# A two-network float32 kernel on one core: a new opening, products behind a postponed norm that wait for less, and splits placed between tiles

### What does this kernel compute?

```python
def mod_norm(x, m, i, g):
    return rms_norm(x, g) * (1 + m[:, 3 * i + 1, None]) + m[:, 3 * i, None]

def ffn_sublayer(x, m, i, g, w1, w2):
    return x + HALF_STEP * m[:, 3 * i + 2, None] * swiglu(mod_norm(x, m, i, g), w1, w2)

# first stack, for l in range(2):
m = (jax.nn.silu(c) @ w_mod[l] + b_mod[l]).reshape(B, 9, 1024)
mc = (jax.nn.silu(c_ctx) @ w_mod[l] + b_mod[l]).reshape(1, 9, 1024)
x = ffn_sublayer(x, m, 0, ...)          # 1024 -> 2 * 2816 -> 1024
xc = ffn_sublayer(xc, mc, 0, ...)
# mod_norm, u = h @ w_in, a convolution, a pooling and an attention mixer, @ w_out, residual
# a second ffn_sublayer (in the last layer for x alone)
x = rms_norm(x, final_g)

# second stack, for layer in range(2):
h = rmsnorm(x, norm_mix); proj = h @ w_in        # three attentions and gates
x = x + merged @ w_out
h = rmsnorm(x, norm_ffn)
u = causal_depthwise_conv(h @ w_up, conv_w, conv_b)
u_a, u_v = jnp.split(u, 2, axis=-1)
x = x + (jax.nn.silu(u_a) * u_v) @ w_down
```

### What was edited?

Opening: the tokens are loaded first, in four pieces with a semaphore each, and the small vectors' loads go to ScalarE's queue. Sums of squares are taken over the token rows by ScalarE alone, with an accumulating output. The quads come in the order scale, shift, the fourth one behind the first unit's weights. VectorE multiplies by scale and norm factor at once and makes `H_lo`; ScalarE adds the shift while it makes `H_hi`; the splits of the first three units stand between these. GpSimd's loads of the bias table come after the first norm's vectors are ready. Behind a postponed norm the joint units run one behind the other, each waiting for its own weights and bank. Units of `conv_glu` after the first step wait for their own bank. Before the 256-column store of the last layer, splits and two evictions are set between the tiles of stream 1.

```diff
+FIRST_QUADS = (2, 3, 0, 1)
...
         def sp_tokens():
-            for p0, tile, n, ap in row_pieces:
-                if tile > 0:
-                    sp.dma_start(rows_in[p0:p0 + n, tile, :], ap).then_inc(s_rows, 16)
-            sp.dma_start(tokens_in[:, 0:2, :], x.rearrange("b (t p) d -> p (b t) d", p=P)).then_inc(s_tok, 16)
-            sp.dma_start(tokens_in[:, 2:4, :], ctx.rearrange("b (t p) d -> p (b t) d", p=P)).then_inc(s_tok, 16)
-            for q in range(3):
+            for tb in range(4):
+                src = (x if tb < 2 else ctx).rearrange("b (t p) d -> p (b t) d", p=P)
+                sp.dma_start(tokens_in[:, tb:tb + 1, :], src[:, tb % 2:tb % 2 + 1, :]).then_inc(s_tok[tb], 16)
+            for j in range(3):
                 for half in range(2):
-                    sp.dma_start(quad_first[q][:, 4 * half:4 * half + 4, :], quad_weights(q, 0, half)) \
-                      .then_inc(quad_first_in[q][half], 16)
+                    sp.dma_start(quad_first[j][:, 4 * half:4 * half + 4, :], quad_weights(FIRST_QUADS[j], 0, half)) \
+                      .then_inc(quad_first_in[j][half], 16)
...
-                    if u == 2 and ph.start == 0 and first:
+                    if u == 0 and ph.start == 0 and first:
...
         @blk.scalar
+        for p0, tile, n, ap in row_pieces:
+            if tile > 0:
+                act.dma_start(rows_in[p0:p0 + n, tile, :], ap).then_inc(s_rows, 16)
...
-            for f in range(KD):
-                act.wait_ge(init_copy, f + n_row_tiles + 1)
-                square(0, f, X[:, f, :])
+            for tb in range(4):
+                act.wait_ge(s_tok[tb], 16)
+                at_least(act, tok_sq, tb)
+                act.activation(sq[:, :, :].rearrange("p a t -> p (a t)"), tokens_in[:, tb, :], ACT.Square,
+                               accum_out=row_sum[:, tb:tb + 1]).then_inc(stat_done if tb == 3 else tok_sq, 1)
...
                 for k in range(KD):
                     high_half(nm, 1, k)
+                    if k in (1, 4) and nm["next"].width == S:
+                        split_ahead(nm["next"], 1 if k == 1 else 2, 0)
                 return
-            if nm["kind"] == "mod":
+            if nm["kind"] == "first":
+                first_split(0)
+                first_split(1)
+                act.wait_ge(mod_ready, 1)
+                for k in range(KD):
+                    act.wait_ge(n_mul, nm["a0"] + k + 1)
+                    for s in range(2):
+                        ins = act.activation(H_hi[:, k, s * S:s * S + S], T1[:, k, s * S:s * S + S], ACT.Identity,
+                                             bias=modv[:, 0, 0, k, s:s + 1])
+                    ins.then_inc(h_hi_done, 1)
+                    if k == 1:
+                        first_split(2)
...
         @blk.vector
+        def first_norm(nm):
+            quad_to_rows(0)
+            quad_sums(0, FIRST_QUADS[0])
+            quad_to_rows(1)
+            quad_sums(1, FIRST_QUADS[1])
+            first_scale()
+            dve.wait_ge(rstd_spread, 1)
+            for k in range(KD):
+                if k == 4:
+                    quad_to_rows(2)
+                    quad_sums(2, FIRST_QUADS[2])
+                for s in range(2):
+                    cols = slice(s * S, s * S + S)
+                    ins = dve.scalar_tensor_tensor(T1[:, k, cols], X[:, k, cols], modv[:, 0, 1, k, s:s + 1], STAT[:, cols],
+                                                   ALU.mult, ALU.mult)
+                ins.then_inc(n_mul, 1)
+            quad_to_rows(3)
+            first_split(0)
+            quad_sums(3, FIRST_QUADS[3])
+            dve.wait_ge(quad_summed, 4)
+            for s in range(2):
+                ins = dve.tensor_tensor(modv[:, 0, 0, :, s], modv[:, 0, 0, :, s], vec("b_mod", 0, KD), ALU.add)
+            ins.then_inc(mod_ready, 1)
+            first_split(1)
+            dve.wait_ge(mod_ready, 1)
+            for k in range(KD):
+                dve.wait_ge(h_hi_done, k + 1)
+                for s in range(2):
+                    cols = slice(s * S, s * S + S)
+                    ins = dve.scalar_tensor_tensor(H_lo[:, k, cols], T1[:, k, cols], modv[:, 0, 0, k, s:s + 1],
+                                                   H_hi[:, k, cols].bitcast(F32), ALU.add, ALU.subtract)
+                ins.then_inc(h_lo_done, 1)
+                if k == 2:
+                    first_split(2)
...
+        def scaled_store(ph, u):
+            t = ph.start + u
+            dve.wait_ge(acc_done, t + 1)
+            dve.tensor_scalar(U[:, ph.more["f0"] + u, 0:ph.width], bank[t % 4][:, 0:ph.width], SCALE, None, ALU.mult) \
+               .then_inc(acc_free, 1)
...
                     if k >= 2:
                         low_half(nm, 1, k - 2)
+                    if k in (2, 5) and nm["next"].width == S:
+                        u = 0 if k == 2 else 1
+                        scaled_store(nm["next"], u)
+                        split_ahead(nm["next"], u + 1, 0)
...
                 dve.tensor_copy(spread_copy[:, :], spread_of(nm)).then_inc(rs_copied, 1)
                 for k in range(KD):
+                    if k == 4 and nm["next"].kind == "conv_glu":
+                        dve.wait_ge(rs_copied, nm["x0"] // KD + 1)
+                        spread_raw(nm["next"], 0)
+                        spread_raw(nm["next"], 1)
...
         @blk.gpsimd
         pool.wait_ge(memset_done, 3)
-        pool_w_load(0)
-        bias_load(0)
...
+            if kind == "first":
+                pool.wait_ge(mod_ready, 1)
+                pool_w_load(0)
+                bias_load(0)
...
         @blk.tensor
+        def raw_units(ph, n, nm):
+
+            kk = ph.k
+
+            def raw_product(v, k):
+                b = (ph.start + v) % 4
+                return product(bank[b][:, 0:S], b, k, XG_hi[:, k, :], XG_lo[:, k, :], k == 0, k == kk - 1)
+
+            for v in range(n):
+                pe.wait_ge(lo_done, ph.start + v + 1)
+                pe.wait_ge(acc_free, ph.start + v - 3)
+                if v == n - 1:
+                    pe_stats(nm)
+                for k in range(kk - 2):
+                    if v == 0:
+                        pe.wait_ge(xg_lo, nm["x0"] + k + 1)
+                    raw_product(v, k)
+            pe_spread(nm)
+            for k in range(kk - 2, kk):
+                pe.wait_ge(xg_lo, nm["x0"] + k + 1)
+                for v in range(n):
+                    ins = raw_product(v, k)
+                    if k == kk - 1:
+                        ins.then_inc(acc_done, 1)
...
                         for v, k in order:
-                            if raw and v == 0:
-                                if k == 2:
-                                    pe_stats(raw)
-                                if k == 5:
-                                    pe_spread(raw)
-                                pe.wait_ge(xg_lo, raw["x0"] + k + 1)
-                            elif v == 0:
+                            if v == 0:
...
-                    if first or ph.more.get("pair"):
+                    if first or ph.kind == "glu":
                         value = ph.start + ph.stride * i - (2 if v == 0 and not (first and ph.kind == "branch") else 0)
                     else:
                         value = t - 3
```

More of the change, by code:

```diff
@@ L277, in build_program @@
     s_rows = sem("s_rows")
-    s_tok = sem("s_tok")
+    s_tok = [sem(f"s_tok{tb}") for tb in range(4)]
+    tok_sq = sem("tok_sq")
     s_bias = sem("s_bias")
@@ L430, in norm @@
         halves = more.get("halves", False)
-        sets["sq"] += 12 if halves else KD
-        sets["add"] += 9 if halves else KD - 2
+        sets["sq"] += 12 if halves else 0 if kind == "first" else KD
+        sets["add"] += 9 if halves else 0 if kind == "first" else KD - 2
         sets["set"] += 2 if halves else 1
@@ L447, in norm @@
                 shifts[0] += 0 if halves else KD
-            else:
+            elif kind != "first":
                 raws[0] += KD
@@ L453, in norm @@
         plan.append(("norm_stats", nm))
-        if more.get("ahead"):
+        if kind == "first":
             plan.append(("quads", None))
-            plan.append(("mod_read", (0, "scale")))
         plan.append(("norm", nm))
@@ L499, in build_program @@
             plan.append(("tokens", None))
-            norm("mod", width=512, seg=0, ahead=True)
+            norm("first", width=512, seg=0)
             ffn(512, ffn_w_in[layer, 0], ffn_w_out[layer, 0], 0, True,
@@ L864, in body @@
                     load(ph, i, u)
-                    if u == 2 and ph.start == 0 and first:
+                    if u == 0 and ph.start == 0 and first:
                         for half in range(2):
-                            sp.dma_start(quad_ring[half][:, :, :], quad_weights(3, 0, half)).then_inc(quad_in[half], 16)
+                            sp.dma_start(quad_ring[half][:, :, :], quad_weights(FIRST_QUADS[3], 0, half)) \
+                              .then_inc(quad_in[half], 16)
```

(101 more changed lines are left out.)

### What does the profiler show before the change?

How to read it: one execution, slowest core, us unless ns; L and a number is a source line. 1 busy time by engine, 2 the same in 40 slices (tenths; PEclk the granted TensorE clock), 3 DMA queues, 4 the chain that set the end, 5 groups by cost and what they waited for, 6 DMA issues and landing times.

```text
span 2763.4 us, 44363 instructions
## 1 busy us (share of the span) xinstructions
PE 2659.9 (96%) x17192; PEld 2324.1 (84%) x17192; DVE 1463.4 (53%) x2113; ACT 1122.9 (41%) x1737; POOL 385.7 (14%) x374
## 2 busy tenths in 40 slices
PE   3999999999999999999999999989999999999998
PEld 2777879779787878777887799988999998899998
DVE  3333335565333335333346555576668777657776
ACT  2322224344222224222233454455556565565554
POOL 3100001033101011101020120120012012002211
PEclk8999999999999999999999999999999999999999
DMA  8555443214545445444323256544455654456563
GB/s 265 175 175 167 126 149 104 84 54 131 185 137 165 124 130 173 136 155 144 99 84 92 81 164 183 166 131 124 141 167 172 183 173 141 123 152 179 170 183 110
DMA packets 653900, 400.56 MB, mean 145 GB/s; under 512 B 11898, under 2 KB 614954, under 8 KB 653610
## 3 DMA queue, kind: packets, MB, share of 16 engines
q1 hardware_dynamic: 651914, 395.01, 47.2%
q0 software_dynamic: 1824, 3.29, 0.7%
HBM read 397.21 MB, written 1.05 MB: 144 GB/s over the span
## 4 chain that ended last, share of the span: by engine, by line
PE 86%; DVE 8%; ACT 3%; issue 1%; DMA 1%; POOL 0%; SPq 0%; DVEq 0%; ACTq 0%; POOLq 0%
PE psum L2173 17%; PE psum L2174 17%; PE psum L2175 17%; PE psum L2285 3%; PE psum L2287 3%; PE psum L2286 3%; DVE w_lo L1235 3%; PE psum L1952 2%; PE psum L2139 2%; PE psum L1990 2%; PE psum L2140 2%; PE psum L2141 2%; PE psum L1992 2%; PE psum L1991 2%; PE psum L2348 1%
## 5 line engine op out<-in xcount | busy, mean ns | idle before, releaser
L1235 DVE TENSOR_TENSOR w_lo<-raw,w_hi 128x1024 fp32r<-128x1024 f32 x609 | 785.8, 1290 | 673.1 <-ACT w_hi L894 671.4
L894 ACT ACTIVATE w_hi<-raw 128x1024 fp32r<-128x1024 f32 x609 | 638.7, 1053 | 417.1 <-PE psum L2175 268.1
L2173 PE MATMUL psum<-H_hi,w_hi 128*128 128x256 f32 (+1 forms) x2128 | 720.9, 339 | 13.3 <-DVE w_lo L1235 7.0
L2174 PE MATMUL psum<-H_hi,w_lo 128*128 128x256 f32 (+1 forms) x2128 | 714.9, 336 | 0.0
L2175 PE MATMUL psum<-H_lo,w_hi 128*128 128x256 f32 (+1 forms) x2128 | 714.4, 336 | 0.0
L2173 PEld LDWEIGHTS psum<-H_hi,w_hi 128*128 128x128 f32 x2128 | 404.9, 190 | 77.5 <-issue 28.9
L2175 PEld LDWEIGHTS psum<-H_lo,w_hi 128*128 128x128 f32 x2128 | 404.9, 190 | 41.8
L2174 PEld LDWEIGHTS psum<-H_hi,w_lo 128*128 128x128 f32 x2128 | 404.9, 190 | 38.9
L1840 POOL TENSOR_TENSOR G_lo<-g,G_hi 128x512 f32 (+3 forms) x132 | 141.9, 1075 | 1439.4 <-ACT G_hi L1010 1138.6
L2285 PE MATMUL psum<-H_hi,w_hi 128*128 128x256 f32 (+1 forms) x960 | 300.6, 313 | 2.4 <-ACT U L1132 2.4
L2287 PE MATMUL psum<-H_lo,w_hi 128*128 128x256 f32 (+1 forms) x960 | 285.4, 297 | 0.0
(11 more groups left out here) (246 smaller groups left out, 3954.9 us busy)
## 6 DMA issues: line engine op xcount, KB each, us to landing
raw<-ffn_w_in SPq DMA_DIRECT2D x176, 512.0 KB, 3.9
raw<-w_in SPq DMA_DIRECT2D x148, 512.0 KB, 3.9
quad_ring<-w_mod SPq DMA_DIRECT2D x66, 1024.0 KB, 6.7
raw<-w_up SPq DMA_DIRECT2D x88, 512.0 KB, 4.1
raw<-ffn_w_out SPq DMA_DIRECT2D x64, 512.0 KB, 3.7
raw<-w_out SPq DMA_DIRECT2D x32, 512.0 KB, 3.7
raw<-w_down SPq DMA_DIRECT2D x32, 512.0 KB, 3.8
raw<-ffn_w_out SPq DMA_DIRECT2D x32, 384.0 KB, 3.3
```

Source lines behind the costliest of these rows:

```text
L894: act.activation(w_hi[:, slot, :], raw[:, slot, :], ACT.Copy).then_inc(hi_done, 1)
L1235: dve.tensor_tensor(w_lo[:, slot, :], raw[:, slot, :], w_hi[:, slot, :].bitcast(F32), ALU.subtract).then_inc(lo_done, 1)
L2173: pe.matmul(o, wh, xh[:, k, 0:width], start=k == 0, stop=False)
L2174: pe.matmul(o, wl, xh[:, k, 0:width], start=False, stop=False)
```

### How fast was the old version?

| what | before |
|---|---|
| median time of 3 runs | 2761.18 us |
| the profiled execution's own time | 2765.37 us |
| its span in the trace | 2763.4 us |
| TensorE matmul busy | 2659.9 us (96%) |
| VectorE busy | 1463.4 us (53%) |
| ScalarE busy | 1122.9 us (41%) |
| GpSimd busy | 385.7 us (14%) |
| share of TensorE in the chain that ended last | 86% |
| mean granted TensorE clock | 0.988 |

### What did the forecast say?

The prediction took the kernel as bound by a serial chain in the opening (then, after the change, by transfer) and later by TensorE with waits for weight splits and banks: 2761 - 25 - 8 = 2728 us, range 2719 to 2740.

### Did it help?

Run time went down by 1.4%.

The changed kernel takes 2722.26 us (median of 4 runs, 2722.14 to 2724.65), the kernel before 2761.91 us (median of 4, 2761.11 to 2763.08). The ratio is 0.9858, with a 95% interval of 0.9841 to 0.9875. The profiled executions have spans of 2763.4 and 2722.8 us, 40.6 us apart; both are slower than their medians, by 3.5 us (2765.37 us) and 2.4 us (2724.65 us). TensorE is busy for 2650.5 us, before for 2659.9 us.

The account below looks back on a forecast made before the run.

Parts of the forecast that it names:

- What reaches the end: Behind the opening: TensorE runs without a pause behind the first product, so all 25 us saved there are on the path.
- The opening, 25 us: First layer's first product: about 11.5 MB land near 35 us, so it starts near 41 us instead of 66.4.
- the tail behind the last quad: End of the opening, last quad to first product: 6 us, against 6.4 us before, with the scaling already done.
- The later places, 8 us: TensorE's later waits for weight splits and banks: 8 of 21.4 us won, the rest comes back.
- The other side: Slow transfers, first product near 60 us; later-placed statistics cost 3 us at each of four postponed norms: 2767 us; slower: 0.02.

### Why was the prediction right in its sum and wrong in both of its terms?

The kernel became faster by 40 us. In the two traces half of that is the opening (the first product of the first layer starts at 46.4 instead of 66.4 us), half is five places in the last 1300 us where TensorE had waited for a weight split or for a bank (20.2 us). The forecast was 2728 us, 25 us from the opening and 8 us from the later waits. The time lies in the range, but the first term was too large and the second much too small. The two errors have opposite signs, so that the sum came within 6 us of the measured 2722.26 us is in part luck.

**What reaches the end.** That TensorE never stops for long after the opening, so that what the opening saves reaches the end in full, held: the distance of 20.1 us between the two kernels at 176 us is still 20.1 us at 1432 us.

**The opening, 25 us.** The step that failed was that the new opening is a transfer of 11.5 MB with 6 us behind it, and the first product near 41 us. The transfer itself came out as forecast: about 400 GB/s from 5 us on, and the last quad (512 columns of the modulation weight) landed by 35.3 us at the latest, against 35 us. But TensorE takes up that quad only at 38.8 us, and the first product came at 46.4 us, in five other kernels with this opening at 43.7 to 46.1 us: 20.0 to 22.7 us earlier than before, not 25. What sets the first product is a chain of engine work which starts when the last small vector has landed, at 13.2 us: vectors and tokens turned on TensorE until about 21.5 us, the norm's factor spread at 23.7 us, quads from 25.4 us, each with a copy, a turn and a sum between VectorE and TensorE, and the scaling of the tiles. Turning the tokens ahead of the vectors, with the same bytes, brought the first product down to 40.2 us; there the quad's transfer is met for the first time (a wait of 0.66 us). Taking the vectors' loads off the token queue brought them in hardly earlier: the last one landed at 13.2 us, before at 13.6 us. The Trainium skill, page "DMA: Bandwidth & Descriptors", section "Issuing engines are not separate DMA queues", says that loads started by several engines run on the same 16 DMA engines and save only the time to start them; by that rule the move gains little, and the trace agrees.

And the tail behind the last quad was 7.6 us (38.8 to 46.4), not 6: the scaling was taken as done, but VectorE had the second half of its tiles (3.2 us) still to do before it could copy the quad's rows.

**The later places, 8 us.** I counted 8 of 21.4 us of waits as won, and took the rest to come back, as VectorE's work stays the same. The mis-sized term measured 20.2 us in the traces (some 16 us by the times of the kernels with one part undone). Two things are in it.

First, the idle time removed was 13.3 us. That waits come back was right at three of the five places: waits of 4.5, 5.7 and 2.8 us for a weight split, 13.0 us, gave 6.4 us, and the rest stands there as other waits (2.5 us in place of the 4.5 us; 1.7, 1.3 and 0.8 us around the place of the 5.7 us; 1.7 us in place of the 2.8 us). At the other two, where TensorE had waited 2.5 and 2.6 us for banks to be free, nothing came back, and 3.5 us were won at each, as shorter waits near them went as well.

Second, 6.9 us are matmuls that no longer run at the low clock; the forecast had no term for them, and the list of waits does not show them at all. After the wait of 5.7 us before the first units behind the first postponed norm, the granted clock was 0.50 (1.2 GHz) for about 13 us in the kernel before, with 15 or 16 matmuls in 3 us where it is 27 at 1.00. With the opening alone the wait was still 5.7 us and the low clock lasted about 3 us. The page "TensorE: Matmul & The Clock Gate" of the Trainium skill, section "HAM oscillation — how this bites in real kernels", describes this: a wait for data lets the clock gate throttle, the products behind it start cold, and the cost is half of the throttled time. The traces agree on both: half of the 10 us between the two low stretches is 5 us, and TensorE's busy time over the 400 us around the wait differs by 4.2 us with the same matmuls.

**Which part made it.** Undoing `raw_units`, the function that runs the units behind a postponed norm one after the other, gave back the lengths of before at two of the five places (418.8 us against 412.7, and 332.9 us against 329.4): 9.6 us by the traces, 6.6 us by the ratio of times. Keeping its order with one wait for all units' weights and banks cost at least as much (ratio 0.9896, against 0.9882 for the old order and 0.9858 for the change), so the gain is the unit's own wait. Letting `conv_glu` wait again for all banks cost 7.2 us by the ratio, 3.6 and 3.7 us at the two places. Taking the splits and evictions out from between the tiles ahead of the 256-column store cost 2 us by the ratio and 3.5 us by the traces, of which 1.6 us are low clock that other kernels with this part had as well. The opening alone took 2741.64 us, a ratio of 0.9917, some 23 us; 2.9 us of its trace's 23.4 us are a different clock at places that the opening does not touch.

**The other side.** That the norm's statistics, placed later, would cost 3 us at each of four postponed norms did not come: the stretches of the trace that hold them became shorter at all four, by 3.4 to 6.2 us.

### What carries over to other kernels?

Where a group of units starts together, let each wait for its own weights and its own bank; a wait for the last of them cost 5.7 us here and then a stretch at the low clock. Expect part of the idle time back at the next unit. Price a wait of some microseconds on a busy TensorE above its length, and read the granted clock in the windows behind it. Before an opening is called transfer-bound, look when the last bytes are used and not only when they land: here they lay ready for 3.5 us, and a chain that starts with the last small load set the first product.

### What was not expected of the hardware?

One wait of 5.7 us on TensorE, in the same place, was followed by a stretch at 0.50 of the clock of about 13 us in the kernel before, 12 us in the changed kernel with the old order, 6 us in the one with a single wait for all units, and 3 us in the one with the opening alone. Between the longest and the shortest that moves the time by some 4 to 5 us, 0.15 to 0.2%. Also the opening varies: five kernels and the changed one, with the same instructions up to the first product, started it between 43.7 and 46.4 us; in the changed kernel's trace the clock was 0.76 from 25 to 30 us, in the one that began at 43.9 us it was 1.00 there. Why the low stretches differ in length was not tested.
